# Decoder trunk on eight cores: far attention scores from turned queries and raw x columns, in place of K over the whole window

**Trace summary.** How to read it: one execution, slowest core, us unless ns; L and a number is a source line. 1 busy time by engine, 2 the same in 40 slices (tenths; PEclk the granted TensorE clock), 3 DMA queues, 4 the chain that set the end, 5 groups by cost and what they waited for, 6 DMA issues and landing times.

```text
span 267.1 us, 5193 instructions; the slowest of 8 cores (266.3 to 267.1 us)
## 1 busy us (share of the span) xinstructions
PE 258.9 (97%) x2073; PEld 236.4 (89%) x2073; DVE 163.5 (61%) x412; ACT 105.1 (39%) x224; POOL 6.6 (2%) x24
## 2 busy tenths in 40 slices
PE   8999999999999899999999999999999999999991
PEld 8888888789879899899899999999999999999981
DVE  1695991282898232336122289987777777777762
ACT  2866871300374521334334334433233233233262
POOL 2000000250000000000000000000000000000000
PEclk9999999999999999999999999999999999999999
DMA  6999994393999999994027994999999999743002
GB/s 166 288 308 324 322 329 168 109 288 112 266 287 316 351 315 334 336 319 153 2 81 171 310 320 157 201 274 327 341 315 330 334 323 301 240 119 120 1 0 81
DMA packets 17016, 63.03 MB, mean 236 GB/s; under 512 B 1888, under 2 KB 2400, under 8 KB 16352
## 3 DMA queue, kind: packets, MB, share of 16 engines
q1 hardware_dynamic: 16704, 62.24, 74.9%
q10 hardware_dynamic: 288, 0.46, 0.5%
HBM read 62.16 MB, written 0.52 MB: 235 GB/s over the span
## 4 chain that ended last, share of the span: by engine, by line
PE 90%; DVE 4%; issue 2%; ACT 2%; POOL 0%; ACTq 0%; POOLq 0%
PE score L996 28%; PE bank L996 14%; PE score L1099 4%; PE bank L1099 4%; PE bank L903 4%; PE bank L902 4%; PE bank L901 4%; PE bank L908 2%; PE score L937 2%; PE score L938 2%; PE bank L942 2%; PE score L942 2%; PE bank L937 2%; PE bank L938 2%; PE score L901 2%
## 5 line engine op out<-in xcount | busy, mean ns | idle before, releaser
L996 PE MATMUL score<-h_norm,w_late 128*128 128x130 f32 x256 | 30.6, 274 | 0.0
L996 PEld LDWEIGHTS score<-h_norm,w_late 128*128 128x128 f32 x256 | 30.0, 190 | 0.5
L550 ACT ACTIVATE act_z<-z_g 128x128 f32<-128x128 f32 x22 | 6.8, 309 | 49.4 <-DVE z_g L740 49.4
L676 DVE TENSOR_TENSOR wd_lo<-wd_raw,wd_hi 128x1024 fp32r<-128x1024 f32 x21 | 25.6, 1218 | 0.0
L510 ACT ACTIVATE wd_hi<-wd_raw 128x1024 fp32r<-128x1024 f32 x22 | 22.9, 1042 | 0.0
L996 PE MATMUL bank<-h_norm,w_late 128*128 128x130 f32 x160 | 19.5, 274 | 0.0
L996 PEld LDWEIGHTS bank<-h_norm,w_late 128*128 128x128 f32 x160 | 19.0, 190 | 0.3
L901 PE MATMUL bank<-wd_hi,a_hi 128*128 128x512 f32 x44 | 18.8, 427 | 0.0
L996 PEld LDWEIGHTS score<-h_norm,w_first 128*128 128x128 f32 x144 | 17.0, 190 | 0.4
L903 PE MATMUL bank<-wd_hi,a_lo 128*128 128x512 f32 x44 | 17.3, 394 | 0.0
L902 PE MATMUL bank<-wd_lo,a_hi 128*128 128x512 f32 x44 | 17.3, 393 | 0.0
(11 more groups left out here) (254 smaller groups left out, 544.3 us busy)
## 6 DMA issues: line engine op xcount, KB each, us to landing
w_late<-in_wb SPq DMA_DIRECT2D x31, 512.0 KB, 17.5
wd_raw<-in_wd SPq DMA_DIRECT2D x22, 512.0 KB, 12.1
w_first<-in_wb SPq DMA_DIRECT2D x19, 512.0 KB, 17.2
w_late<-in_wa SPq DMA_DIRECT2D x8, 512.0 KB, 13.8
x_raw<-in_xt SPq DMA_DIRECT2D x7, 512.0 KB, 8.5
w_first<-in_wa SPq DMA_DIRECT2D x7, 512.0 KB, 13.0
x_far<-in_xk SPq DMA_DIRECT2D x2, 1536.0 KB, 19.0
wv_raw<-in_wv SPq DMA_DIRECT2D x2, 1024.0 KB, 10.3
```

What stands on the lines that cost most here:

```text
L676: dve.tensor_tensor(wd_lo[:, n], wd_raw[:, n], wd_hi[:, n].bitcast(F32), ALU.subtract).then_inc(wd_made, 1)
L996: ins = pe.matmul(p, tile[:, k, :], rhs(k), start=first and k == ks[0], stop=last and k == ks[-1])
```

**Old kernel.**

- time, median of 3 runs: 268.78 us (268.76 to 268.80)
- time of the profiled execution: 268.93 us
- span of its slowest core, first to last instruction: 267.1 us (all cores 266.3 to 267.1)
- granted TensorE clock, mean by core: 0.994 to 0.999
- busy: TensorE / VectorE / ScalarE / GpSimd: 258.9 / 163.5 / 105.1 / 6.6 us
- DMA read: 62.16 MB, mean 236 GB/s
- chain of waits that ended last: TensorE 90%, VectorE 4%

**Computes.**

```python
D_MODEL = 1024; SEQ = 1024; DEPTH = 1; D_ATTN = D_CONV = 512; HEAD_DIM = 64; N_HEADS = 8
DILATED_CONFIGS = ((128, 1), (512, 4), (2048, 16))     # (window, dilation)
D_FF = 2816

def dilated_branch(q, k, v, slopes, window, dilation):
    # query t attends to t, t-d, ..., t-window; ALiBi bias; returns o, row max, denominator
...
def dilated_attention(q, k, v):
    outs = [dilated_branch(q, k, v, slopes, w, d) for (w, d) in DILATED_CONFIGS]
    # the three branches are merged by their row maxima and denominators
...
def hybrid_mixer(h, w_in, mix_conv_w, attn_out_g, conv_out_g, w_out):
    q, k, v, gate_b, gate_c, u = split(h @ w_in)
    attn = group_rmsnorm(dilated_attention(heads(q) * HEAD_DIM ** -0.5, heads(k), heads(v)), attn_out_g, N_HEADS)
    y = group_rmsnorm(gate_b * causal_dwconv(gate_c * u, mix_conv_w), conv_out_g, N_CONV_GROUPS)
    return concatenate([attn, y]) @ w_out

def conv_glu_ffn(h, ffn_up, ffn_conv_w, ffn_down):
    gate, val = split(causal_dwconv(h @ ffn_up, ffn_conv_w))
    return (silu(gate) * val) @ ffn_down

def reference(x, ...):
    x = x + hybrid_mixer(rmsnorm(x, norm1_g), ...)
    x = x + conv_glu_ffn(rmsnorm(x, norm2_g), ...)
    return rmsnorm(x, final_norm_g)
```

**Change tried.** K is formed for the 256 near tokens only. For the far scores the queries are multiplied with Wk turned (`qt`: 16 steps, each with four 64-row f32 matmuls of 144 columns), and the turned queries with raw x columns, over all eight channel tiles (`far`: eight blocks of 8 f32 matmuls, 144 columns); the inverse norms of the far tokens are applied to the scores by VectorE, from sums of squares of their own (`squares`, `sumfar`, `ssfar`). The 128 queries are ordered by position modulo 16, as eight blocks of 16 tokens by 8 heads; a block reaches 144 far keys, 48 of them at dilation 16. The loads change with it: near x 1 MB, x columns, turned Wk and more x rows in place of the 4 MB of x. The far product (`main`, `fine`) uses 64-row and 32-row tiles; turning a block takes two transposes and three or four matmuls with the identity. V is interleaved with K. The weight ring has 20 places; 13 of them and two more are free only after the scores or the far product.

```diff
-W_RING = 21
-W_FIRST, W_MID = 7, 1
-X_RING, WK_RING, PROB_RING, WD_RING = 3, 3, 4, 4
-GROUPS = 4
+W_RING, W_EARLY, W_EXTRA, W_FIRST = 20, 7, 2, 6
+WK_RING, PROB_RING, WD_RING = 3, 3, 4
+GROUPS, FINE = 4, 16
 NEAR = 2 * P
-FAR_SPAN = 2 * P
-LOT = P // GROUPS
+MIDDLE = 3 * P
+MAIN, REST = 64, 32
+REST_TILE = (2, 1, 3, 0)
+FAR_AT = (0, 1, 3, 2)
+MARGIN = 32
+SLOT = MARGIN + 432
+HALO_MARGIN = 32
 OUT_EARLY = 2
 PLAIN = 2
 DOWN_LAG = 4
 SIDED = 3
 DVE_OUT = 640
 SPLIT_LAG = 1
-FIRST = 256
 WARM_UP = 12
-WV_PARTS = 2
-SS_AFTER = 5
+WV_PARTS = 4
+V_LAG = 2
+SS_AFTER = 6
+X_WITH = ((0,), (1,), (2, 3), (4, 5), (6, 7), (), (), ())
 FIRST_SET, SECOND_SET = (0, 1, 6, 7), (2, 3, 4, 5)
-
-
-def key_order(S):
-
-    far = S - NEAR
-    return [GROUPS * m + g for g in range(GROUPS) for m in reversed(range(far // GROUPS))] + list(range(far, S))
-
-
-def mixer_steps(NJ):
+QT_EVEN, QT_ODD = (0, 6, 2, 4), (1, 7, 3, 5)
+
+
+def far_keys():
+
+    groups = []
+    for g in range(GROUPS):
+        fine = [list(range(GROUPS * r + g, MIDDLE, FINE)) for r in range(GROUPS)]
+        coarse = [w for w in reversed(range(MIDDLE, 2 * MIDDLE)) if w % GROUPS == g]
+        main_first = REST_TILE[g] >= 2
+        main, rest = (coarse[:MAIN], coarse[MAIN:]) if main_first else (coarse[REST:], coarse[:REST])
+        groups.append((fine, main, rest, coarse))
+    return groups
+
+
+def mixer_steps(NJ, KT):
 
     q = [("p", "q", j) for j in range(NJ)]
     c, u, b = ([("p", what, j) for j in range(NJ)] for what in "cub")
-    soft = lambda h: [("exp", h), ("soft", h)]
-    steps = [q[0], q[1], ("qk", 0), q[2], ("exp", 0), ("exp", 1), ("soft", 0), ("soft", 1),
-             ("qk", 1), q[3], ("exp", 2), ("exp", 3), ("tp", 0), ("soft", 2), ("soft", 3), ("tp", 1),
-             ("qk", 2), c[0], ("halo",), ("exp", 4), ("exp", 5), ("tp", 2), ("soft", 4), ("soft", 5), ("tp", 3),
-             ("qk", 3), u[0], ("softh",), ("exp", 6), ("exp", 7), ("tp", 4), ("soft", 6), ("soft", 7), b[0], ("tp", 5),
-             c[1], ("tph",), ("tp", 6), u[1], ("cst", 0), ("tp", 7), b[1], c[2], u[2], ("cst", 1), b[2], c[3], u[3], ("cst", 2), b[3]]
+    squares = [("squares", k) for k in range(KT)]
+    soft = lambda n: [("exp", n), ("soft", n)]
+    steps = q + [("qt", n) for n in range(2 * KT)]
+    steps += [c[0], *squares[0:2], u[0], *squares[2:4], b[0], *squares[4:6], c[1], *squares[6:8], ("sumfar",), u[1], ("ssfar", 0), ("ssfar", 1)]
+    steps += [("near", 0), ("far", 0), *soft(0), ("far", 1), *soft(1), b[1], ("tp", 0), c[2], ("tp", 1), ("cst", 0),
+              ("near", 1), ("far", 2), *soft(2), ("far", 3), *soft(3), u[2], ("tp", 2), b[2], ("tp", 3), ("cst", 1),
+              ("near", 2), ("far", 4), *soft(4), ("far", 5), *soft(5), ("halo",), ("tp", 4), c[3], ("tp", 5),
+              ("near", 3), ("far", 6), *soft(6), ("far", 7), *soft(7), u[3], ("softh",), ("tp", 6), b[3], ("tph",), ("tp", 7), ("cst", 2)]
     return steps
 
 
...
 def context_steps(KT, NJ):
 
-    steps = [("ctx", pair, m) for pair in range(2) for m in range(KT // 2)] + [("ctxend",)]
-    return steps + [("pv", 0), ("cst", NJ - 1), ("pv", 1), ("as", 0), ("pv", 2), ("as", 1), ("pv", 3), ("as", 2), ("outA", 0), ("as", 3)] + \
-        [("outA", d) for d in range(1, OUT_EARLY)]
+    steps = []
+    for k in range(0, KT, 2):
+        steps += [("main", k)] + [("fine", k), ("fine", k + 1)] + [("main", k + 1)]
+    return steps + [("ctxend",)] + [("pv", 0), ("cst", NJ - 1), ("pv", 1), ("as", 0), ("pv", 2), ("as", 1), ("pv", 3), ("as", 2),
+                                    ("outA", 0), ("as", 3)] + [("outA", d) for d in range(1, OUT_EARLY)]
 
...
             sp.dma_start(head[:], head_d).then_inc(head_in, 16)
-            load_x(0)
-            for k in range(1, KT):
-                load_wk(k)
-                load_x(k)
-                if k in (3, 5):
-                    load_wv((3, 5).index(k))
+            load_x(1)
+            load_wk(1)
+            load_x(2)
+            load_x(3)
+            load_wk(2)
+            load_wv(0)
+            load_x(4)
+            load_x(5)
+            load_wk(3)
+            load_x(6)
+            load_x(7)
+            load_wk(4)
+            load_wv(1)
+            load_wk(5)
+            load_wk(6)
+            load_wv(2)
+            load_wk(7)
+            load_wv(3)
             sp.dma_start(params[:], params_d).then_inc(params_in, 16)
-            sp.dma_start(x_own[:], xo).then_inc(own_in, 16)
-            for n in range(W_FIRST):
+            for n in range(NJ):
                 load_w(n)
-            sp.wait_ge(ss_full, 1)
+            sp.wait_ge(cleared, FIRST_CLEARED)
+            sp.dma_start(halo_prob[0:HALO * LOT, HALO_MARGIN:HALO_MARGIN + HW], halo_bias_d).then_inc(halo_in, 16)
+            sp.wait_ge(k_full, NJ)
+            sp.dma_start(w_turned[:], wt).then_inc(wt_in, 16)
+            load_w(NJ)
+            load_xc(0)
+            load_w(NJ + 1)
+            load_xc(1)
+            load_w(NJ + 2)
+            load_xc(2)
+            load_xc(3)
+            load_w(NJ + 3)
+            load_w(NJ + 4)
+            sp.wait_ge(qt_full, 2 * KT)
             sp.dma_start(bias[:], bias_d).then_inc(bias_in, 16)
-            sp.wait_ge(k_full, 2 * NJ)
-            sp.dma_start(halo_prob[:], halo_bias_d).then_inc(halo_in, 16)
-            for n in range(W_FIRST, W_FIRST + W_MID):
-                load_w(n)
-            sp.wait_ge(v_full, 2)
-            loaded = W_FIRST + W_MID
-            for n in range(2):
-                for n_w in range(loaded, loaded + 4):
-                    load_w(n_w)
-                loaded += 4
-                tiles = slice(n * (GROUPS - 1), (n + 1) * (GROUPS - 1))
-                sp.dma_start(x_far[:, tiles, :], xk[:, tiles, :]).then_inc(x_far_in[n], 16)
-            for n in range(loaded, W_RING + len(mixer_tiles)):
+            load_w(NJ + 5)
+            sp.wait_ge(far_rstd, 2)
+            sp.dma_start(x_far[:, 0:3, :], xk[:, 0:3, :]).then_inc(x_far_in[0], 16)
+            load_w(NJ + 6)
+            load_w(NJ + 7)
+            sp.dma_start(x_far[:, 3:3 + GROUPS, :], xk[:, 3:3 + GROUPS, :]).then_inc(x_far_in[1], 16)
+            for n in range(NJ + 8, n_mix + W_RING):
                 load_w(n)
...
             for s in steps:
                 use = ring_use(s)
...
+                if s[0] == "qt":
+                    n = s[1]
+                    jj, k = divmod(n, KT)
+                    act.wait_ge(qt_full, n + 1)
+                    act.activation(q_turned[:, k, :, 4 * jj:4 * jj + 4:2, :].rearrange("p b h i -> p h b i"),
+                                   banks[QT_EVEN[n % 4]][:, 0:2 * QW].rearrange("p (h b i) -> p h b i", h=2, i=FINE), ACT.Copy,
+                                   scale=g1[:, k:k + 1]).then_inc(qt_by_act, 1)
+                elif s[0] == "squares":
+                    k = s[1]
+                    if k == 0:
+                        act.wait_ge(v_full, 2)
+                    act.wait_ge(xc_in[(0, 0, 1, 1, 1, 2, 3, 3)[k]], 16)
+                    if k >= 3:
+                        act.wait_ge(far_summed, k - 2)
+                    act.activation(sq_far[:, 0 if k == 0 else 1 + k % 2, :], x_cols(k, 0, XC), ACT.Square).then_inc(far_squared, 1)
+                elif s[0] == "sumfar":
+                    act.wait_ge(far_summed, KT - 1)
+                    act.activation(far_hi, sq_far[:, 0, :], ACT.Copy).then_inc(far_hi_made, 1)
+                elif s[0] == "ssfar":
+                    part = (slice(0, 512), slice(512, XC))[s[1]]
+                    act.wait_ge(ring_full, number[s] + 1)
+                    logs = log(log_far[:, part], banks[banks_of[s][0]][:, 0:part.stop - part.start])
+                    if s[1] == 1:
+                        act.wait_ge(act_chain, logs)
+                        act.activation(rstd[:, 0:RT].rearrange("p (g c) -> p g c", g=GROUPS)[:, :, NEAR:NEAR + GROUP],
+                                       log_far[:, 0:GROUPS * GROUP].rearrange("p (g c) -> p g c", g=GROUPS), ACT.Exp,
+                                       scale=-0.5).then_inc(far_rstd, 1)
+                        act.activation(rstd[:, RT + NEAR:RT + NEAR + 4], log_far[:, GROUPS * GROUP:XC], ACT.Exp,
+                                       scale=-0.5).then_inc(far_rstd, 1)
...
+                elif s[0] == "far":
+                    n = s[1]
+                    if n == 0:
                         dve.wait_ge(bias_in, 16)
-                    dve.wait_ge(score_full, j + 1)
-                    for h in (2 * j, 2 * j + 1):
-                        if h >= PROB_RING:
-                            dve.wait_ge(turn_full, tp_number["tp", h - PROB_RING] + 1)
-                        dve.memset(marker[:, 0:1], 0.0)
-                        done = link(dve.tensor_tensor_reduce(prob[:, h % PROB_RING, :], banks[h % 2], bias[:, h, :],
-                                                             1.0, -3e38, ALU.add, ALU.max, m_raw[:, h:h + 1]))
-                        dve.wait_ge(dve_chain, done)
```

(249 more changed lines are left out.)

704 lines of the change are left out of this document (325 added, 379 removed).

**Estimate beforehand.** TensorE was taken to bound the kernel where the change acts. Savings of 32.5 and 2.5 us against added work and waits summed to -2.3 us off 268.8 us: 266.5 us, range 261.0 to 272.5 us.

**Effect.** New time over old: 1.117, so slower.

The changed kernel took 300.46 us (median of 4 runs) against 268.79 us: 1.117 times the time before, 95% interval 1.115 to 1.119. The changed kernel is 31.7 us slower, where 2.3 us faster was forecast. The profiled execution took 299.87 us, and the span of its slowest core was 297.8 us; the other cores ended at 286.3 to 292.4 us, while before all lay within 0.8 us.

What follows compares the result with a forecast made beforehand.

Steps and rivals of the forecast that it cites:

- +2.5 us for new waits: Across the kernel: waits for late loads, with fewer other waits, add 2.5 us net.
- which the loads allow: K and V stage: ending near 27.5 us fits the loads, 5.2 MB at some 300 GB/s.
- The late weights of one projection: Second block's projections: x_far (1.5 MB) stands ahead of their weights, which land some 3 us late at 320 GB/s.
- K and V, forecast -32.5 us: Opening K and V stage: ends near 27.5 us instead of near 60 us, saving 32.5 us.
- Its terms for the new stage (5, 10.5 and 10.4 us): K and V stage: start near 5 us, reduced K work 10.5 us, unchanged V work 10.4 us.
- Far scores: Far scores: 128 f32 records of 144 columns, about 125 ns each, add 16 us.
- Turning the queries: Query turn: 128 records in pairs of row halves, 63 ns each, add 8 us.
- Halo scores: Halo scores: the change adds 2 us.
- Turning the probabilities: Probability turning: two transposes and three or four matmuls add some 0.4 us a block, 3 us in all.
- The far product at full clock: Far product: 64 records at 109 ns, 64 at 54 ns, 256 in four row tiles: 18.4 us, saving 2.5 us.
- The 24-row matmuls: Far product: 256 records in four row tiles at about 31 ns; running together was shown by no row.
- The slower case that the forecast named: Far product: weight loads hold small row tiles to 55 ns a record, 6 us longer, 272.5 us total.

**Why the prediction was wrong.**

The forecast was 266.5 us with a range to 272.5 us; the kernel took 300.46 us.

**The main cause: TensorE, hardly ever idle before, now waits for operands, and runs at half clock after the waits.** On the slowest core the waits behind the start-up are 18.8 us (6.5 for the third K tile, 4.9 and 4.1 for the weights of two projections, 1.8 for the sums of the far norms, and 1.5 in small ones) against 1.8 us before: +17.0 us. The same operations at the two levels of the granted clock, 1.2 and 2.4 GHz, give the clock's part. Two projections took 6.36 us behind a wait where two others of the same shape took 3.84 us; the stretches of K and V behind the first wait lost 2.9 us, these projections 2.5, the next one and the turning beside it 2.4, the last turning 1.3, the far product 5.1 (25.8 against 20.7 us at full clock). That is some 14 us, and 17 + 14 = 31 us, against a difference of 30.7 us between the spans. The 14 us are worked out; a run shows 8.2 us of them: with the waits filled by useless matmuls, and no load or order changed, the kernel took 292.3 us in place of 300.5 us. Taking most causes of the waits off, with parts of the far scores and norms left out but every matmul kept, brought the kernel to 282.6 us and its best core to a span of 272.4 us.

**The step that failed: only +2.5 us for new waits, and with it, of K and V ending at 27.5 us, "which the loads allow".** The forecast compared bytes with a rate: 5.2 MB at 300 GB/s should end by the time that K and V are done. In the first 28 us the loads moved only 191 GB/s. And K over 1024 tokens had been work to do while the loads ran: 43.5 us of it before (5.44 us for each of eight input tiles), 11.4 us after (1.43 us), for the same 2 MB of Wk and 2 MB of Wv. TensorE now uses up its operands faster than they come. A smaller part is a matter of order. ScalarE, which works in program order, waited 5.75 us for a Wv tile with the third Wk tile behind it, which is needed first; the sequencer that issues the loads stood before a Wk place that this Wk tile had to free, and no new load was issued between 9.7 and 15.7 us. With the first Wv load one Wk tile later in the queue, and its split one tile later, ScalarE split that Wk tile at 9.45 us in place of 14.36 us; but TensorE then waited 4.0 us at the first V product, so of the 6.5 us only 1.8 us went. K and V ended at 37.8 us, not at 27.5 us: 6.5 us of wait, 2.9 us of half clock and 0.9 us of work. The Trainium skill, DMA: Bandwidth & Descriptors, "Anatomy of one DMA — SWDGE (gpsimd) path", says that any semaphore wait happens on the issuing sequencer before dispatch. The trace agrees: a wait in the list held every load behind it, from 9.7 to 15.7 us.

**The late weights of one projection were foreseen, not the others.** About 3 us were put down for the weights of the projection behind 1.5 MB of x rows; the wait was 4.1 us. The other such wait, 4.9 us, came between 34 and 64 us, where the loads ran at 300 GB/s without a hole and still brought too little. Saving 2.4 MB of x columns there took this wait away but gained only 3.0 us, since a second limit lay behind, with a wait of 6.5 us: eight squares and their sums on ScalarE and VectorE, tied in program order to the projections. With six of these eight off as well the kernel took 289.3 us, and 287.0 us by its two fastest executions: 11 to 13 us came back. Part of that is clock, as the far product ran over 24 us on seven of eight cores in the one run and on two in the other.

**The clock was not in the sum at all.** It was 0.994 to 0.999 before, in a kernel that let TensorE stand for 1.8 us in all behind the start-up. It fell to 0.50 in the stretch behind the first hole. The Trainium skill, TensorE: Matmul & The Clock Gate, "What's actually happening", puts it so: "the default state is throttled, and activity releases the throttle." With the waits filled the mean clocks were 0.982 to 1.000, which agrees.

**The work terms were nearly right in sum.** K and V, forecast -32.5 us: without its waits and the half clock this stage went from 62.6 to 28.4 us, -34.2 us. The forecast had taken 217 ns for an fp32r record of 512 columns, by 46 records in 10 us of which two are cut off at the ends; the timeline has 227 ns. Its terms for the new stage (5, 10.5 and 10.4 us) add up to 25.9 us and not to the 27.5 us that it went on with, which by luck lies near the 28.4 us. Far scores: 16.2 us measured (four pairs of blocks at 4.05 us), 16 forecast. Turning the queries: 8.1 us, 8 forecast. Halo scores +2.0 us, as forecast. Turning the probabilities was mis-sized: a block takes 0.89 us in the first four and some 1.35 us in the others against 0.43 us, and the halo turn 1.9 us, together +7 us where +3 stood. The far product at full clock takes 20.7 us against 21.4 us, a gain of 0.7 us where 2.5 us stood: its 64-row part took 2.12 us for 16 records, 133 ns each, where 109 ns stood. The 24-row matmuls took 27 ns a record (32 records in some 0.85 us) where 31 ns stood, but that is luck: 31 ns four at a time is 124 ns for one, a little more than the 119 ns of a record of 132 columns, and they have 64. By columns alone, four at a time, they would take half of 27 ns. The Trainium skill, TensorE: Matmul & The Clock Gate, "Wait — 56ns, not 53.3ns?", says that matmuls never start less than about 25 ns apart however few columns they have; the 27 ns agree with it. The slower case that the forecast named, 55 ns a record for weight loads, did not happen. In sum the forecast had TensorE's own work 4.8 us shorter; it is within about 1 us of before: 266.1 us on the best core of the run with most waits taken off (span less waits and added matmuls) against 265.3 us. So there was no gain to set against the waits.

**What stays open.** The half clock in the far product isn't explained by long waits. Four matmuls of 128 columns put ahead of the turning of the halo row change it: without them the far product took over 24 us on 17 of 32 cores in the traces of four kernels, with them on 3 of 24 in three. On all of these 20 cores the granted clock fell before the far product's first matmul, and was 0.50 in its first microsecond, so its small row tiles do not start the fall. What comes before it is the turning of the halo row, a wait of 0.7 us and then eight small matmuls of 8 and 16 columns; between these and the far product the clock fell on 28 of the 32 cores, and with the four matmuls, which fill the wait, on 4 of 24. Whether the wait or the small matmuls tip it wasn't tried, and it isn't known why the half clock lasts through the first half of the far product on some cores and ends sooner on others.

**To carry to other kernels.**

When a change takes work from an engine that was busy all the time, count what that work was hiding: lay the arrival of each operand beside the new time at which it is wanted, and follow each in-order list (loads, ScalarE, VectorE) for an entry that waits in front of one that is ready. Price every new hole of some microseconds with the half clock behind it as well; here that nearly doubled the cost by the account above. A wait that is removed may only uncover the next one, as the far sums did, so take two suspects off together as well as one alone.

**What the runs showed of the hardware.**

- The clock fell in a stretch in which TensorE stood for 4 to 6.5 us and stayed at about half for 5 to 7 us of full work after it, so a hole of 4.9 us cost 7.4 us in all (two projections behind it took 6.36 us in place of 3.84 us).
- With TensorE nearly busy, 14.05 of 14.20 us, the clock of the far product was 0.52, and on one core of the same execution 1.00. The clock had fallen before the first matmul of the far product. The cores of this execution differed by 11.5 us in their spans, those of the kernel before by 0.8 us in its profiled execution.
- Small f32 matmuls of 64 columns in four row tiles, with 128 weight columns, took 27 ns a record. Turning a block by two transposes and three or four matmuls with the identity took 0.89 to 1.40 us, against 0.43 us for four transposes of 128 columns.
